# Streaming the weights of a hybrid decoder layer in pairs of units: transfers of 1 MB, 8 KB to a partition, on eight cores

**Profile.** How to read it: one execution, slowest core, us unless ns; L and a number is a source line. 1 busy time by engine, 2 the same in 40 slices (tenths; PEclk the granted TensorE clock), 3 DMA queues, 4 the chain that set the end, 5 groups by cost and what they waited for, 6 DMA issues and landing times.

```text
span 710.2 us, 9252 instructions; the slowest of 8 cores (704.7 to 710.2 us)
## 1 busy us (share of the span) xinstructions
PE 632.2 (89%) x3898; PEld 370.9 (52%) x3898; DVE 163.1 (23%) x302; ACT 131.0 (18%) x198; POOL 61.8 (9%) x46
## 2 busy tenths in 40 slices
PE   4468989999999999996999999999999999875673
PEld 0024555556666666663666666667777465510110
DVE  1221312112342324677200006011322200010102
ACT  0221212210112222120321211134122121100000
POOL 1022412210000001000000000024011000000000
PEclk9899999999999999996999999999999999997998
DMA  8999999999988999993899999999999999999992
GB/s 263 341 329 330 337 327 333 335 331 334 323 265 258 303 319 317 301 333 142 251 306 311 325 323 292 309 333 335 323 338 332 328 336 320 341 334 309 337 330 72
DMA packets 60552, 218.47 MB, mean 308 GB/s; under 512 B 6880, under 2 KB 7136, under 8 KB 60384
## 3 DMA queue, kind: packets, MB, share of 16 engines
q1 hardware_dynamic: 60512, 217.89, 94.4%
HBM read 217.34 MB, written 0.52 MB: 307 GB/s over the span
## 4 chain that ended last, share of the span: by engine, by line
PE 57%; DMA 23%; issue 10%; DVE 4%; POOL 3%; SPq 1%; ACT 1%; DVEq 0%; ACTq 0%; POOLq 0%
PE ps L792 21%; DMA raw<-stream 21%; PE ps L815 9%; PE ps L908 4%; PE ps L887 4%; PE ps L843 3%; PE ps L888 3%; PE ps L889 3%; DMA x_rows<-own_rows 3%; PE ps L844 2%; PE ps L845 2%; POOL sqs L574 2%; POOL xl L560 1%; PE ps L965 1%; SPq L519 1%
## 5 line engine op out<-in xcount | busy, mean ns | idle before, releaser
L792 PE MATMUL ps<-raw,own 128*64 128x512 f32 x832 | 220.0, 626 | 31.2 <-DMA raw<-stream 31.1
L815 PEld LDWEIGHTS ps<-q,raw 128*128 128x128 f32 x768 | 90.5, 192 | 18.0 <-DMA raw<-stream 8.8
L792 PEld LDWEIGHTS ps<-raw,own 128*64 128x64 f32 x832 | 47.1, 138 | 93.9 <-DMA raw<-stream 54.6
L815 PE MATMUL ps<-q,raw 128*128 128x64 f32 x768 | 93.2, 274 | 2.0 <-DMA raw<-stream 1.3
L560 POOL TENSOR_TENSOR xl<-raw,xh 128x224 fp32r<-128x224 f32 x24 | 31.9, 1330 | 483.8 <-ACT xh L620 483.8
L686 ACT ACTIVATE ut<-ps,nw 128x512 f32<-128x512 f32 (+1 forms) x48 | 29.6, 616 | 159.2 <-PE ps L889 159.2
L1175 DVE SCALAR_TENSOR_TENSOR tr<-ps,nw,tr 128x512 fp32r<-128x512 f32 (+1 forms) x48 | 31.7, 660 | 118.6 <-ACT tr L668 118.4
L843 PE MATMUL ps<-xh,tr 128*128 128x256 f32 (+3 forms) x160 | 55.3, 346 | 0.0
L668 ACT ACTIVATE tr<-ps,nw 128x512 fp32r<-128x512 f32 (+1 forms) x48 | 29.5, 614 | 137.3 <-PE ps L815 137.3
L887 PE MATMUL ps<-pt_hi,xh 128*128 128x256 f32 (+3 forms) x160 | 54.6, 341 | 0.0
L908 PEld LDWEIGHTS ps<-raw,ut 128*64 128x64 f32 x768 | 43.4, 137 | 20.0 <-issue 16.7
(11 more groups left out here) (166 smaller groups left out, 429.6 us busy)
## 6 DMA issues: line engine op xcount, KB each, us to landing
raw<-stream SPq DMA_DIRECT2D x408, 512.0 KB, 11.6
x_rows<-own_rows SPq DMA_DIRECT2D x1, 1024.0 KB, 19.2
ik_raw<-ikw SPq DMA_DIRECT2D x1, 640.0 KB, 20.3
x_t<-own_t SPq DMA_DIRECT2D x1, 512.0 KB, 3.8
x_again<-own_rows SPq DMA_DIRECT2D x2, 256.0 KB, 15.5
post_b<-post_w SPq DMA_DIRECT2D x2, 256.0 KB, 17.2
out<-o_rows SPq DMA_DIRECT2D x4, 128.0 KB, 2.4
cst<-consts SPq DMA_DIRECT2D x1, 66.0 KB, 3.6
```

Source lines behind the costliest of these rows:

```text
L792: ins = mm(ps[T * par:T * par + T, p % 2, :], rows[:, k, :], w[:, GC * par:GC * par + GC], start=k == 0, stop=k == units_of(name) - 1)
L815: ins = mm(dst, w[:, P * n:P * n + P], q, start=first, stop=last)
```

**Old kernel.**

- Time, median of 3 runs: 715.18 us (713.69 to 716.98)
- Profiled execution: its own time, span of its slowest core: 712.44 us, 710.2 us
- TensorE matmul busy: 632.2 us, 89% of the span
- VectorE, ScalarE, GpSimd busy: 163.1, 131.0, 61.8 us
- DMA: 218.47 MB, mean 308 GB/s; 60552 packets, of them 60384 under 8 KB
- Chain that ended last: PE 57%, DMA 23%, issue 10%, DVE 4%, POOL 3%
- PE waits for the stream, ahead of line 792 (PE, PEld): 58.3 us, 122.2 us
- One transfer of a unit, issue to landing: 11.6 us median

**Reference program.**

```python
def hybrid_layer(x, mem, pre_norm_w, w_in, ret_gn_w, mem_norm_w, w_mem_kv,
                 w_up_ret, w_up_dsa, w_up_mem, w_o, post_norm_w):
    h = rms_norm(x, pre_norm_w)                     # x: (1, 512, 2048)
    z = h @ w_in
    (rq, rk, rv, rg, aq, ak, av, ag, iq, ik, iw, mq, mg,
     g_ret, g_dsa, g_mem) = jnp.split(z, points, axis=-1)
...
    y_ret = jax.nn.silu(rg) * head_group_norm(o_ret, ret_gn_w)
    y_dsa = jax.nn.silu(ag) * o_dsa
    y_mem = jax.nn.silu(mg) * memory_cross_attention(mq, mem, mem_norm_w, w_mem_kv)
    merged = (jax.nn.sigmoid(g_ret) * (y_ret @ w_up_ret)
              + jax.nn.sigmoid(g_dsa) * (y_dsa @ w_up_dsa)
              + jax.nn.sigmoid(g_mem) * (y_mem @ w_up_mem))
    out = merged @ w_o
    return x + rms_norm(out, post_norm_w)
```

**Patch.** Two consecutive units come in one transfer: 1 MB, 8 KB to a partition. The ring has six slots of a pair each, so 12 units of room where there were 11. The stream is laid out in DRAM as 204 pairs. A pair's slot is filled again once both units that it held are used up, and both units of a pair land with one semaphore. The additional 4 KB per partition of the ring is made by laying `merged` over `bias`, and `of_tokens` over the upper half of `ix`. `of_tokens` is therefore built behind the causal scores and not at the start, and one table of tanh waits for the last of the spare rows.

```diff
-RAW = 11
-RAW_GROWS = ()
-RAW_JOINS = 12
+PAIRS = 6
...
+def raw_slot(u):
+    return u // 2 % PAIRS, u // 2 // PAIRS
...
-        raw, _ = place("raw", [P, RAW, UNIT])
+        raw, _ = place("raw", [P, PAIRS, 2, UNIT])
...
-        merged, at_merged = place("merged", [P, 2, 8 * T])
+        merged, _ = place("merged", [P, 2, 8 * T], at=at_bias)
...
-        of_tokens, _ = place("of_tokens", [P, BLOCKS, P], at=at_merged)
+        of_tokens, _ = place("of_tokens", [P, BLOCKS, P], at=at_idx + 10240)
...
-            def unit(u):
-                slot, _, before = RAW_SLOTS[u]
-                if before is not None:
+            def pair(v):
+                slot = v % PAIRS
+                for before in (2 * (v - PAIRS), 2 * (v - PAIRS) + 1):
+                    if before < 0:
+                        continue
                     if UNITS[before][0] in KEPT:
                         sp.wait_ge(lo_dve, SPLIT[before] + 1)
                         sp.wait_ge(lo_pool, SPLIT[before] + 1)
                     else:
                         sp.wait_ge(used, WEIGHT[before] + 1)
-                elif slot >= RAW:
-                    sp.wait_ge(used, used_by(*RAW_GROWS[slot - RAW]))
-                sp.dma_start(raw_place(u), stream[u]).then_inc(raw_in[slot], 16)
+                sp.dma_start(raw[:, slot, :, :], stream[v]).then_inc(raw_in[slot], 16)
...
-            for u in range(RAW):
-                unit(u)
+            for v in range(PAIRS):
+                pair(v)
...
-            for u in range(RAW, len(UNITS)):
-                unit(u)
-                if UNITS[u] == ("out", 0, 0):
+            for v in range(PAIRS, len(UNITS) // 2):
+                pair(v)
+                if ("out", 0, 0) in UNITS[2 * v:2 * v + 2]:
...
-                        act.wait_ge(relu_used, IDX_HEADS // 2)
+                        act.wait_ge(misc_full, MISC_AT[("spare", 2)] + 1)
...
-                for j in range(BLOCKS):
-                    ins = V.tensor_copy(of_tokens[:, j, :]...)
-                st.then(ins)
...
+                for j in range(BLOCKS):
+                    ins = V.tensor_copy(of_tokens[:, j, :]...)
+                st.then(ins)
...
-    stream = np.empty((len(UNITS), P, UNIT), np.float32)
+    stream = np.empty((len(UNITS) // 2, P, 2, UNIT), np.float32)
...
-        stream[u] = part.reshape(P, UNIT)
+        stream[u // 2, :, u % 2] = part.reshape(P, UNIT)
```

More of the change, by code:

```diff
@@ L439, in build @@
         o_rows, _ = place("o_rows", [P, 2, GC], at=at_xl + 12288)
-        raw_more = []
         ps = ctx.enter_context(nc.psum_tensor("ps", [P, 8, 512], F32))
@@ L444, in build @@
         q_of = {R: q1, A: q0, M: q1}
-        raw_in = [sem(f"raw_in{i}") for i in range(RAW + len(RAW_GROWS))]
+        raw_in = [sem(f"raw_in{i}") for i in range(PAIRS)]
         small_in, own_in, ik_in, again_in, stored = (sem("small_in"), sem("own_in"), sem("ik_in"), sem("again_in"),
@@ L467, in raw_place @@
         def raw_place(u):
-            slot = RAW_SLOTS[u][0]
-            return raw[:, slot, :] if slot < RAW else raw_more[slot - RAW][:, :]
+            return raw[:, raw_slot(u)[0], u % 2, :]
         def split_parts(u):
@@ L589, in split @@
                     return
-                slot, uses, _ = RAW_SLOTS[u]
+                slot, uses = raw_slot(u)
                 act.wait_ge(raw_in[slot], 16 * (uses + 1))
@@ L1081, in own_rows_weighed @@
                                 ALU.mult).then_inc(own_ready, 1)
-                for j in range(BLOCKS):
-                    ins = V.tensor_copy(of_tokens[:, j, :].rearrange("p (h t) -> p h t", h=8),
-                                        ident[:, RUN * j:RUN * j + RUN].unsqueeze(1).to_broadcast([P, 8, RUN]))
-                st.then(ins)
             def own_factors():
@@ L1300, in causal_scores @@
                 dve.wait_ge(misc_free, MISC_AT[it] + 1)
+                for j in range(BLOCKS):
+                    ins = V.tensor_copy(of_tokens[:, j, :].rearrange("p (h t) -> p h t", h=8),
+                                        ident[:, RUN * j:RUN * j + RUN].unsqueeze(1).to_broadcast([P, 8, RUN]))
+                st.then(ins)
             def select_keys():
```

**Predicted.** The prediction took the DMA stream to bound early and late stretches, about 330 us, and TensorE 340 to 480 us. Terms: -11.5 + 1.1 + 1 = -9.4 us, so 706 us, 8 times in 10 between 695 and 719 us.

**After the run.** New time over old: 0.9945, so faster.

The changed kernel takes 710.46 us (median of 10 runs, 709.11 to 712.61) against 714.72 us before: the ratio is 0.9945 with a 95% interval of 0.9932 to 0.9959, so 0.55% faster, some 4 us. The forecast was 706 us, 9.2 us less than the 715.18 us then on record for the kernel before.

What follows compares the result with a forecast made beforehand.

Steps and rivals of the forecast that it cites:

- the costs of pairing: At the kernel's start and end: two units of matmuls after the last landing, +1.1 us, and a later start, +1 us.
- the later release of a pair's slot: In the ring: a pair's slot comes free a unit later, but the ring is a unit longer; no time counted.
- the stream limits an early and a late stretch: DMA full from 30 to 120 and 480 to 690 us; only such stretches shorten; TensorE busy from 340 to 480 us.
- The rate of the 8 KB packets: In the full-DMA stretches: 3.5% faster, a little under half the 8% from 356 against 329 GB/s in one load.
- The forecast term of 11.5 us: Over the stretches where DMA is full: 330 x 0.035 = 11.5 us less.
- the assumed 330 us: Time a faster stream can shorten: about 90 + 80 + 130 = 300 us plus some 30 us at its edges.
- the tail: At the end: two units of 1.10 us of matmuls follow the last landing instead of one, +1.1 us.
- mostly hidden because the stream is the limit there: At the start: waiting for 1 MB and 0.5 MB more ahead of the own rows, 1.6 us each, mostly hidden.
- The way to the other side: Whole kernel: rate stays 331 GB/s, longer TensorE gaps, only costs remain, 719 us; slower by over 0.5% given 0.22.

**Why the forecast had the direction right and the size wrong.**

**The main cause.** The kernel became 0.55% faster because two effects of opposite sign met. The 8 KB packets raise the stream's rate by 2% (332 to 338 GB/s), which is worth 9.1 us: the same kernel with pairs in 4 KB packets took 718.62 us, a ratio to the kernel before of 1.0072, against 0.9945 for the changed kernel. Delivering units in pairs costs 6.1 us: single units of 4 KB packets in twelve slots, with the tiles placed as in the changed kernel, took 712.82 us, ratio 0.9987, against the 1.0072 of pairs of the same packets. A twelfth unit of room with the moved tiles gives back 0.9 us. By the intervals of the ratios the first term is good to about 1.5 us, the second to 1.3 and the third to 0.7. Their sum, -3.9 us, is the measured gain by construction, as each is the difference of two neighbouring ratios; what checks the first is that large packets in one part of the stream and in the other give 4.2 and 5.6 us, 9.8 together.

**Where the forecast of 9.4 us and the measured 3.9 part.** The packets brought 2.4 us less than forecast (9.1 for 11.5), the costs of pairing were 4.0 us more (6.1 for 2.1), and the 0.9 us of the room and the tiles had been put at nothing, as the unit of room was set against the later release of a pair's slot.

**The forecast that the stream limits an early and a late stretch, and that a faster one shortens both: right.** With the large packets only in the first 100 of the 204 pairs the time fell by 4.2 us against pairs in small packets, with them only in the last 104 by 5.6 us. Both parts count, also the early one, though TensorE is busy throughout from 340 to 480 us: that stretch only passes on what was won ahead of it. A comparison of before and after hides this. TensorE walks the same schedule in all these kernels, so the time at which it comes to a fixed instruction can be compared. The first sums of squares of the keys, behind unit 92 of 408, come at 163.4 us before and at 163.7 after (means of the cores); the pairs in small packets reach them at 166.3 us, so 2.9 us had been lost and 2.6 us won.

**The rate of the 8 KB packets, forecast as 3.5%: wrong, it is 2%.** It was taken as a little under half of what one load of one core showed, 356 against 329 GB/s in three microseconds. The eight cores of that very execution showed 323 to 380 GB/s over four microseconds at that place, but windows of four microseconds of small packets scatter from 259 to 364, and the bare stream on eight cores holds 332 and 339 GB/s over 280 and 300 us. The forecast term of 11.5 us thus measured 9.1 us. It is off by less than the rate is, as 2% of the assumed 330 us would be 6.6 us. The count of 330 us was short: before 480 us it took 30 to 120 us and an edge, but the large packets had won their 2.6 us over all of the first 163 us. From the start to 163 us and from 480 us to the end are some 385 us, 2% of which is an estimate of 7.7 us, and the 9.1 us, good to about 1.5, agree with that.

**The costs of pairing, forecast as 2.1 us in all (1.1 for the tail, 1 for the start): the step that failed most; they are 6.1 us.** The tail was sized nearly right: two units behind the last landing take 1.96 us where one takes 1.10 us, +0.9 us for the forecast +1.1. The wrong step was that lateness at the start would be "mostly hidden because the stream is the limit there". A unit that lands with its neighbour is late by up to a unit's transfer (512 KB at 332 GB/s, 1.6 us), and where TensorE waits for a landing nothing hides that. The traces show 1.8 us at the first sums of squares (166.3 us with pairs in small packets, 164.5 with single units of the same packets in the same room), carried on through the busy stretch (430.3 and 428.6 us at the mean of the group norm, behind unit 236). Behind it another 2.6 us arise, 281.8 us to the end instead of 279.2; 0.9 of them are the tail.

For the rest the forecast had set the later release of a pair's slot against the longer ring and counted nothing. The traces do not bear this out. When TensorE comes to the mean of the group norm, DMA has moved 130.91 MB with pairs and 131.42 MB with single units in the same room (means of the cores, whose ranges do not meet). The lead of the stream is one unit shorter, 0.51 MB, which is 1.5 us at 332 GB/s when the last stretch begins, in which the stream is the limit again. It is as short as with the eleven single slots of the kernel before, 130.95 MB: pairing took the twelfth unit of room away again. Together 1.8, 1.5 and 0.9 us make 4.2 of the 4.3 us by which the mean spans of these two profiled executions differ (712.1 and 707.8 us). That the short lead comes from a slot's being free only when both of its units are used is argued and not shown, as no run changed that alone; and what the 6.1 us of the ratios have above the 4.3 us of one pair of executions stays open, though 1.3 of it is within the interval.

**The way to the other side (the rate stays, and only the costs remain, 719 us): it describes the kernel with the packets taken back.** Pairs in 4 KB packets took 718.62 us. The match with 719 is in part luck, as the 2.1 us of costs that the forecast counted would have given 717 us. Its reason was half true: the cores together do press on a limit, since a lone core streams at 421 GB/s and one of eight at 332, but the 8 KB packets gain all the same, 2.0% on eight cores and 1.4% on one. The Trainium skill's page "HBM Reference", section Specifications (TRN2), states that the two cores of a pair share their memory's bandwidth, about 358 GB/s each, and that a core alone reaches about 425 GB/s. The runs here agree with the second (421 to 427) and stay somewhat below the first (332 to 339). The Trainium skill's page "Perfetto Trace Analysis", section DMA Optimizations, says that batching small transfers into larger ones, as 2 KB into 4 KB or 8 KB, can raise the throughput dramatically. Of this the runs have only the step from 4 KB to 8 KB, and it gives 2%.

**What to carry to other kernels.**

Larger packets and coarser delivery are two things, even if one edit brings both: price each by itself, and look for a layout that has the large packets without making the consumer wait for two units. A cost of lateness was not hidden here where the stream is the limit; there it was paid in full (1.8 us for the 1.6 us of one unit). The room of a ring counts less when its slots are coarser: twelve units in six pairs led the consumer no further than eleven single slots. A rate read from a few microseconds of one core is no measurement: all cores of the same trace are to be asked, or the bare stream is to be run.

**What the runs showed of the hardware.**

- A bare stream with six transfers of 1 MB in flight runs at 332 GB/s per core in 4 KB packets and 337 to 339 GB/s in 8 KB packets when all eight cores stream, and at 421 and 427 GB/s when one does.
- Computation beside it costs the stream nothing that shows here: the full kernels hold 331.8 and 338.4 GB/s (mean of the cores, 30 to 120 us).
- The median packet takes 159 ns for 4 KB and 309 ns for 8 KB, on the lone core as on the eight. What sharing adds lies in the longer ones: the mean is 199 and 385 ns on core 0 of eight, and 159 and 311 ns on the lone core.
- The rate over a few microseconds scatters widely: in packets of 4 KB, windows of 4 us between 30 and 118 us show 259 to 364 GB/s on single cores whose mean over 30 to 120 us is 330 to 333.
